# Half of the modulation slots of the recurrent stage multiplied and summed on GpSimd, TensorE only adding over partitions

## The edit

Of the 56 slots of the recurrent stage, the third and fourth of every four (28 slots) go through GpSimd. It multiplies the slot's four blocks, in their own buffer, each by the value of the first vector for that row, adds the four to one block `wsum` (128 x 512), and TensorE adds that block over the partitions with a window of ones: one block in place of four. The second vector (the context's) has no part in these columns, which only the latent stream uses. `wsum` is a single buffer. `FILL` is counted in blocks of the new list and gets smaller.

```diff
-FILL = (16, 4, 4, 4, 12, 12, 48)
+POOLED = [u for u in range(EARLY, MSLOTS) if u % 4 >= 2]
+MOD_WORK = [(u, n) for u in range(MSLOTS) for n in ([4] if u in POOLED else range(4))]
+WORK_END = [sum(u < end for u, _ in MOD_WORK) for end in MSTART]
+FILL = (10, 3, 3, 3, 7, 7, 24)
...
+        onewin = at("onewin", MW, 71.46875)
+        wsum = at("wsum", 512, 69.25)
...
+        @block.gpsimd
+        def _(pool):
+            pool.wait_ge(sem("c_act"), 1)
+            for i, u in enumerate(POOLED):
+                q = MOD_AT + u
+                w = RAW[q % RING]
+                pool.wait_ge(raw_loaded[q % RING], 16 * (q // RING + 1))
+                for n in range(4):
+                    k = 4 * (u % 4) + n
+                    pool.tensor_scalar(w[:, n * 512:(n + 1) * 512], w[:, n * 512:(n + 1) * 512], csil[:, 2 * k:2 * k + 1], None,
+                                       ALU.mult).then_inc(sem("pool_scaled"), 1)
+                pool.wait_ge(sem("pool_scaled"), 5 * i + 4)
+                pool.tensor_tensor(w[:, 0:1024], w[:, 0:1024], w[:, 1024:2048], ALU.add).then_inc(sem("pool_scaled"), 1)
+                pool.wait_ge(sem("pool_scaled"), 5 * i + 5)
+                if i:
+                    pool.wait_ge(mod_used, POOLED[i - 1] + 1)
+                pool.tensor_tensor(wsum[:, :], w[:, 0:512], w[:, 512:1024], ALU.add).then_inc(sem("pool_sum"), 1)
...
+            def pooled_block(u, g, stop=False):
+
+                lo = 2 * (MGROUPS - 1 - g)
+                pe.wait_ge(sem("pool_sum"), POOLED.index(u) + 1)
+                pe.matmul(PS[7][0:16, :], onewin[:, lo:lo + 16], wsum[:, :], start=False, stop=stop,
+                          skip_group_check=True).then_inc(mod_used, 1)
...
                 for _ in range(count):
                     c = filled[0]
                     filled[0] += 1
-                    u, n = c // 4, c % 4
+                    u, n = MOD_WORK[c]
+                    m = max(m for m in range(len(ROUNDS)) if MSTART[m] <= u)
+                    g, first, last = (u - MSTART[m]) // 4, c == WORK_END[m], c == WORK_END[m + 1] - 1
+                    if n == 4:
+                        pooled_block(u, g, last)
+                        continue
...
-                fill(min(FILL[3], 4 * MSTART[3] - filled[0]) if n < 2 * NL - 1 else 4 * MSTART[3] - filled[0])
+                fill(min(FILL[3], WORK_END[3] - filled[0]) if n < 2 * NL - 1 else WORK_END[3] - filled[0])
...
-            fill(4 * MSLOTS - filled[0])
+            fill(WORK_END[4] - filled[0])
```

More of the change, by code:

```diff
@@ L173, in build @@
         csil = at("csil", 2 * KD, 71.75)
+        MW = 4 * MGROUPS - 2
+        onewin = at("onewin", MW, 71.46875)
+        wsum = at("wsum", 512, 69.25)
         W0 = 72
@@ L204, in build @@
         sel_if = wk("sel_if", P, 148, rows=32)
-        MW = 4 * MGROUPS - 2
         cwin = wk("cwin", KD * MW, 148.5)
@@ L768, in _ @@
             own.wait()
+            mid = 2 * MGROUPS - 2
+            own.done(dve.memset(onewin[:, :], 0.0))
+            own.wait()
+            own.done(dve.memset(onewin[:, mid:mid + 1], 1.0))
             dve.wait_ge(sem("c_act"), 1)
-            mid = 2 * MGROUPS - 2
             dve.tensor_copy(cwin[:, :].rearrange("p (k w) -> p k w", w=MW)[:, :, mid:mid + 2],
@@ L1384, in fill @@
                         pe.wait_ge(raw_loaded[q % RING], 16 * (q // RING + 1))
-                    m = max(m for m in range(len(ROUNDS)) if MSTART[m] <= u)
-                    mod_block(u, n, q % RING, (u - MSTART[m]) // 4, c == 4 * MSTART[m], c == 4 * MSTART[m + 1] - 1)
+                    mod_block(u, n, q % RING, g, first, last)
             pe.wait_ge(sem("c_ready"), 1)
```

## What the kernel has to compute

```python
def trunk_layer(x, ctx, c_act, cc_act, w_mod, b_mod, ...):      # c_act = silu(c), width 2048
    mod = (c_act @ w_mod + b_mod)[:, None, :]                   # w_mod: 2048 x 12288
    mod_c = (cc_act @ w_mod + b_mod)[None, None, :]
    sh1, sc1, gt1, sh2, sc2, gt2 = jnp.split(mod, 6, axis=-1)
    csh1, csc1, ... = jnp.split(mod_c, 6, axis=-1)              # only csh1, csc1 are used
    h = rmsnorm(x, g_norm1) * (1 + sc1) + sh1
    hc = rmsnorm(ctx, g_norm1) * (1 + csc1) + csh1
    ... = project_heads(h, ...), project_heads(hc, ...)
    (lat_gla, lat_ml), _ = recurrent_groups(lat_in, ctx_in, False)
    x = x + gt1 * merge_groups(...)
    h2 = rmsnorm(x, g_norm2) * (1 + sc2) + sh2
    return x + gt2 * conv_ffn(h2, ...)
```

## Baseline

| what | value |
|---|---|
| time, median of 3 runs | 3277.22 us (3274.02 to 3285.91) |
| span of the profiled execution | 3279.7 us |
| TensorE matmul busy | 3095.3 us (94%) |
| VectorE busy | 1736.7 us (53%) |
| ScalarE busy | 1212.8 us (37%) |
| GpSimd busy | 0.2 us (4 instructions) |
| mean DMA rate | 162 GB/s |
| blocks of `w_mod` on TensorE (L1362), whole kernel | 784 records, 351.4 us |

### Its profile

The page is one execution under the profiler, slowest core; times in us unless marked ns, Lnnn a source line. Parts: engine busy times, 40 slices in busy tenths (PEclk is TensorE's granted clock), DMA queues, the critical chain, the costliest instruction groups (busy, mean ns, idle before and its releaser), DMA issues.

```text
span 3279.7 us, 52783 instructions
## 1 busy us (share of the span) xinstructions
PE 3095.3 (94%) x20970; PEld 2696.3 (82%) x20970; DVE 1736.7 (53%) x2506; ACT 1212.8 (37%) x1579; POOL 0.2 (0%) x4
## 2 busy tenths in 40 slices
PE   8999999899969899999999899999999799999978
PEld 1287889344359799999999799999999799987978
DVE  2322234560266777777544566666544786443565
ACT  1122235310133344444333445554433544442343
POOL 0000000000000000000000000000000000000000
PEclk9999999899989899999999999999999899985989
DMA  9822234456604354555454345455455244440433
GB/s 334 306 103 90 91 140 179 142 197 214 236 0 155 138 181 179 181 185 184 158 187 180 128 158 186 182 179 182 168 183 186 97 174 170 167 157 0 141 117 131
DMA packets 72972, 530.18 MB, mean 162 GB/s; under 512 B 8128, under 2 KB 8672, under 8 KB 9264
## 3 DMA queue, kind: packets, MB, share of 16 engines
q1 hardware_dynamic: 71280, 520.13, 44.4%
q10 hardware_dynamic: 1600, 8.73, 0.7%
HBM read 526.72 MB, written 2.10 MB: 161 GB/s over the span
## 4 chain that ended last, share of the span: by engine, by line
PE 71%; DVE 4%; ACT 1%; issue 1%; DMA 0%; DVEq 0%; ACTq 0%
PE ps L1307 20%; PE ps L1308 20%; PE ps L1309 20%; PE ps L1362 3%; PE ps L1698 2%; PE ps L1579 2%; PE ps L1695 1%; DVE ssq L758 1%; PE ps L1354 0%; ACT hi L376 0%; PE ps L1708 0%; DVE lo L709 0%; PE ps L1559 0%; PE ps L1506 0%; PE ps L1304 0%
## 5 line engine op out<-in xcount | busy, mean ns | idle before, releaser
L709 DVE TENSOR_TENSOR lo<-raw,hi 128x1024 fp32r<-128x1024 f32 x796 | 939.7, 1222 | 1066.6 <-ACT hi L376 1066.5
L376 ACT ACTIVATE hi<-raw 128x1024 fp32r<-128x1024 f32 x796 | 798.8, 1051 | 1261.0 <-PE ps L1309 1104.0
L1307 PE MATMUL ps<-x2h,hi 128*128 128x256 f32 x1376 | 392.2, 285 | 11.2 <-DVE x2l L720 11.2
L1308 PE MATMUL ps<-x2l,hi 128*128 128x256 f32 x1376 | 391.7, 285 | 0.0
L1309 PE MATMUL ps<-x2h,lo 128*128 128x256 f32 x1376 | 391.7, 285 | 0.0
L1362 PE MATMUL ps<-raw,cwin 128*16 128x512 f32 x784 | 351.4, 606 | 17.5 <-DVE cwin L771 7.7
L1307 PE MATMUL ps<-xph,hi 128*128 128x256 f32 x1024 | 292.2, 285 | 8.9 <-DVE xpl L751 8.8
L1362 PEld LDWEIGHTS ps<-raw,cwin 128*16 128x16 f32 x784 | 74.6, 98 | 273.0 <-issue 250.7
L1308 PE MATMUL ps<-xpl,hi 128*128 128x256 f32 x1024 | 291.3, 285 | 0.0
L1309 PE MATMUL ps<-xph,lo 128*128 128x256 f32 x1024 | 291.2, 284 | 0.0
L1307 PEld LDWEIGHTS ps<-x2h,hi 128*128 128x128 f32 x1376 | 266.4, 194 | 12.4 <-issue 11.2
(11 more groups left out here) (352 smaller groups left out, 6602.2 us busy)
## 6 DMA issues: line engine op xcount, KB each, us to landing
raw<-in_weights SPq DMA_DIRECT2D x494, 1024.0 KB, 4.8
xf<-in_xt ACTq DMA_DIRECT2D x1, 4096.0 KB, 20.2
R<-in_xt ACTq DMA_DIRECT2D x1, 2048.0 KB, 8.0
out<-R SPq DMA_DIRECT2D x1, 2048.0 KB, 6.3
maskn<-in_maskn ACTq DMA_DIRECT2D x1, 512.0 KB, 5.9
ptr<-in_pt ACTq DMA_DIRECT2D x2, 256.0 KB, 3.6
vec<-in_vec ACTq DMA_DIRECT2D x1, 411.5 KB, 6.3
rep_sel<-in_rep_sel ACTq DMA_DIRECT2D x1, 256.0 KB, 25.0
```

The costliest lines, as they stand in the source:

```text
L376: act.activation(HI[p % PAIR][:, c], RAW[p % RING][:, c], ACT.Copy).then_inc(hi_ready, 1)
L709: dve.tensor_tensor(LO[p % PAIR][:, c], RAW[p % RING][:, c], HI[p % PAIR][:, c].bitcast(F32), ALU.subtract).then_inc(lo_ready, 1)
L1307: pe.matmul(o, wh, ah, start=start, stop=False, **kw)
L1308: pe.matmul(o, wh, al, start=False, stop=False, **kw)
```

## Timing with the edit

Change in run time: +1.3%.

The changed kernel took 3322.41 us (median of 4 runs, 3318.0 to 3324.24) against 3279.25 us for the kernel before: ratio 1.0132, 95% interval 1.0115 to 1.0149, so about 43 us slower. The forecast was 3237 us.

A forecast was written before the change was run, and what follows sets the result against it. TensorE bounds the stage, then GpSimd's 28 slots: about 220 us plus some 10 us of VectorE waits against about 270 us leave 40 of the 72 us saved, 3277 - 40 = 3237 us, range 3205 to 3290 (8 in 10).

The forecast's parts named there:

- TensorE bounds the stage, and each block removed counts: Around the change, 640 to 880 us: TensorE is the limit, busy nearly every window; each fill block costs 0.862 us.
- 84 blocks fewer, at most 72 us: Fill blocks of the 56 slots: 224 blocks (193 us) become 140 (121 us), removing at most 72 us.
- A multiplication of 512 columns at 0.6 us on VectorE, 1.6 to 2.0 times that on GpSimd: GpSimd's work per slot: 4.3 us at VectorE's speed, times 1.6 to 2.0, gives 7 to 8.6 us.
- the forecast for a slot: GpSimd's four multiplications and two adds per slot: 7 to 8.6 us, 196 to 240 us in all.
- 28 slots take 220 us, hand-over included: Fill part of the stage, about 270 us: cannot end before 28 GpSimd slots at 7.8 us each, about 220 us.
- Loading is not the limit: Slot loads in the stage: four slots per 15.6 us need 269 GB/s, below the long fill's 300.
- Waits for VectorE uncovered, some 10 us: Recurrent steps: their own waits for VectorE, no longer covered by fill blocks, take some 10 us more.
- The way to slower: a slot costs 12 us because GpSimd and VectorE hinder each other: Strongest way to slower: 12 us slots make fills take 336 us, 3343 us in all; slower by over 0.5%: chance 0.18.

## Looking back

### Why the prediction was wrong

The main cause of the slower time is GpSimd's own time for a slot. It needs 9.9 us where VectorE is idle and 10.9 us in the mean: 6.19 for the four multiplications, 2.34 for the add of 1024 columns, 1.26 for the one of 512. 28 slots are 305 us of work and, with waits, 345 us from first to last, while the whole stage took 307 us before. TensorE waited 79.4 us for the sums. With the multiplications alone left out the kernel took 3253.79 us, 68.6 us less than the changed kernel; with half as many slots on GpSimd it took 3262.62 us, 17.1 us less than the kernel before, and the wait for the sums was 15.5 us.

Point by point:

- *TensorE bounds the stage, and each block removed counts.* Right. With no GpSimd work, and TensorE taking one block of each of those slots as soon as it was loaded, the kernel took 3213.96 us, 64.5 us less than before.
- *84 blocks fewer, at most 72 us.* The count was wrong by 8. The kernel before ran 8 blocks past the end of its list, and the change dropped these too; taken away alone they gave 8.3 us. The bound was 92 x 0.862 = 79 us.
- *A multiplication of 512 columns at 0.6 us on VectorE, 1.6 to 2.0 times that on GpSimd.* This is the step that failed. It allowed 0.96 to 1.2 us, with a factor for which no row gave a source. A multiplication measured 1.557 us at best and 1.77 us in the mean, 2.6 to 3 times the 0.6 us. With the adds, the forecast for a slot was 7 to 8.6 us and the sum was made with 7.8; the mean was 10.9. The adds, forecast at 3.1 to 3.8 us, took 3.6 with VectorE idle and 3.9 in the mean. The Trainium skill, "GPSIMD Engine Reference", section 4.1, says that one-input elementwise operations run there roughly at line rate; the trace does not agree for this one, a float32 multiplication by one value per partition: it took longer than the add of two such blocks, 1.557 against 1.26 us, and the measurement decides. The Trainium skill, "GPSIMD Engine Reference", section 3.1, puts a two-input add of 2048 columns at 4497 ns, by which one of 1024 would take an estimated 2.2 us; the trace agrees, with 2.34.
- *28 slots take 220 us, hand-over included.* They took 345 us (583.17 to 928.5), 127 more than 28 x 7.8. Of these, 86 are GpSimd's work and 41 its waits, for which the 7.8 us had little room: 24.2 us for slots to be loaded again, 12.5 for TensorE to take the last sum, the rest between its own instructions. The single sum buffer was no cause: with the sum written into the slot itself, so that GpSimd never waits for TensorE to take it, the kernel took 3322.17 us, the same, and GpSimd's waits for loads rose to 39.9 us. What those waits for loads cost stays open.
- *Loading is not the limit.* Right for TensorE, which waited for no load in the changed kernel. Each load there waits for TensorE to have used a slot, and so GpSimd had the 24.2 us of waits just named.
- *Waits for VectorE uncovered, some 10 us.* Mis-sized: TensorE's waits for blocks that VectorE prepares for the recurrent steps rose by 17.4 us, from 4.2 to 21.6. Fewer blocks between the steps uncovered only a part: without GpSimd's work these waits are 11.2 us. The rest comes from slower VectorE instructions that nothing covers any more. The waits for the operands of one kind of step (`qk`) are 0.8 us with the blocks removed and GpSimd idle, 1.7 with the blocks in place and GpSimd busy, and 11.1 with the blocks removed and GpSimd busy.
- *Nothing was set down for TensorE's clock.* The granted clock of the stage fell from 0.96 to 0.83. The 92 blocks fewer should have taken 79 us off TensorE's busy time. Without GpSimd's work they did: 214.6 us busy in place of 293.4, at a granted clock of 0.94. In the changed kernel as many matrix instructions, 793 in the same order, are busy for 239.1 us, so 24.5 us of the gain were lost in longer instructions. No run changed the clock alone.
- *The way to slower: a slot costs 12 us because GpSimd and VectorE hinder each other.* The direction came true, its reason only in a small part, and its number by luck: from slot to slot it was 12.3 us (345 / 28), but of these 9.9 are work beside an idle VectorE, 1.0 is what the mean has above that, and 1.4 are waits. The same kind of GpSimd work beside the untouched kernel before, on a block that no one else uses, made it only 9.1 us slower (3287.56 us), though VectorE's instructions grew from 684 to 971 ns. The Trainium skill, "SBUF — State Buffer", section "Who interferes with whom", says that a VectorE instruction with two SBUF inputs contends with a GpSimd instruction that reads SBUF. The trace agrees: such an instruction, begun 0.3 us after a GpSimd add, took 2.83 us in place of 0.68.

The whole in steps, each between two measured kernels: the removed blocks give 64.5 us; the adds, the hand-over and the contention that comes with them take 39.8 back (3213.96 to 3253.79 us); the multiplications take 68.6 more (to 3322.41 us). No run divides the 39.8 us, but the traces show what grew with the adds in the stage: waits for the sum from 0 to 24.8 us, waits for the `qk` operands from 0.8 to 13.8, and TensorE's busy time for nearly the same instructions (793 and 794) from 214.6 to 225.8 us, at a granted clock of 0.91 in place of 0.94.

### What to carry to other kernels

Before moving work to an engine without a single row in the profile, divide the length of the stage by the number of pieces: here 307 / 28 = 11 us per slot, waits included, was only the break-even with the stage before, and to win the 72 us it had to be about 8.4. It came to 12.3, 10.9 of work and 1.4 of waits. If the estimate of a piece is within a factor of 1.5 of that, time one piece before moving half of the work. An in-order queue with fixed places for the moved results makes the quick engine wait for the slow one at each place, so put over only as much as the slow engine does with room to spare: with 14 slots in place of 28, 154 us of GpSimd's work in the stage, the kernel was 17.1 us faster than before (3262.62 us), about 8 of them from the useless blocks.

Count the instructions in a stage against what the program should have: between the two sets of small transposes the trace of before has 240 records, 120 blocks, where 28 slots have 112. The 8 useless ones cost 8.3 us.

### What the runs showed of the hardware that was not expected

- On GpSimd a float32 multiplication of 128x512 by a per-partition value takes 1.557 us at best, longer than the add of two such blocks at 1.26 us. With GpSimd's work put beside the untouched kernel, where input and output were one and the same block, an add of 512 columns took 1.12 us in the mean of 84.
- GpSimd and VectorE stretch each other, though VectorE was busy for only 43% of the stage (148.57 of 348 us): its two-operand instructions of 512 columns went from 684 to as much as 1176 ns in the mean, GpSimd's multiplications from 1.56 us with VectorE idle to 1.77 in the mean.
- TensorE ran slower behind its waits for GpSimd: after one of 8.12 us, with the granted clock at 0.55, four records took 3.62 us in place of 1.89. Over the stage, 793 matrix instructions were busy for 239.1 us at a granted clock of 0.83, and as many in the same order, without GpSimd's work, for 214.6 us at 0.94.
